# Five edits to a hybrid decoder layer: order of projections, merged matmuls, mask rows, no drain between stages, squares on GpSimd

## The diff under test

- Projections: the retention values (`rv`) are projected among the early rotated projections, and two of the four retention gates (`rg`) take their old place. Weights S4 are loaded second instead of fifth.
- `kvg`: the selected and the window values share their left operand, and one matmul of 256 columns replaces two of 128.
- The matmul on the overlap matrix joins the value product of the compressed branch: its right operand grows from 65 to 97 columns (64 values, 32 overlaps, 1 sum). `ovl` is now kept for each of the four tiles of a sequence.
- The mask of the compressed branch is no longer added by a matmul with the identity: 32 more rows of keys (`later`) and queries (`step`) give it within the score matmul. GpSimd copies these rows at the start of each tile.
- The drain at the end of a branch is left out but for the last one of a tile; the top-k step follows the last compressed branch step.
- The square after the relu moves from ScalarE to GpSimd, with two relu buffers.

```diff
     c["c_sin"] = np.concatenate([sin, sin, sin, sin], 0)
-    cc = np.arange(128)[:, None]
-    tt = np.arange(S)[None, :]
-    c["c_cmpmask"] = np.where((16 * cc + 31 <= tt) & (cc < 127), 0.0, NEG).astype(np.float32)
+    j = np.arange(32)
+    c["c_step"] = ((np.arange(CH)[None, :] + 1) // 16 == j[:, None]).astype(np.float32)
+    hidden = np.arange(128)[None, None, :] > 32 * np.arange(NCH_FULL)[None, :, None] + j[:, None, None] - 2
+    c["c_later"] = np.where(hidden, NEG, 0.0).astype(np.float32)
     k = np.arange(128)[:, None]
...
     ovl[:127, 32] = 1.0
-    c["c_ovl"] = ovl
+    there = np.arange(128)[:, None] <= 32 * np.arange(NCH_FULL)[None, :] + 30
+    c["c_ovl"] = np.where(there[:, :, None], ovl[:, None, :], 0.0).astype(np.float32)
     t = np.arange(S)
...
         vcmpT = sb("vcmpT", [64, 2, 128], BF16)
-        vcmp_aug = sb("vcmp_aug", [128, 2, 66], BF16)
+        vcmp_aug = sb("vcmp_aug", [128, 2, 98], BF16)
         state = sb("state", [64, 4, 128], F32)
...
         for n in range(NT):
-            keys += [(n, k) for k in ("S0", "S1", "S2", "S3", "S4", "S5", "CK", "CV")]
+            keys += [(n, k) for k in ("S0", "S4", "S1", "S2", "S3", "S5", "CK", "CV")]
             keys += ffn_keys(n - 1) if n > 0 else []
...
                             pushed += 1
-                            final = stage == "s" and r == 3 and kt == kts[-1]
-                            flush = final or (stage != "s" and r == 3 and kt == kts[-1])
-                            while len(pend) > (0 if flush else 2):
+                            final = stage == "s" and g == 1 and r == 3 and kt == kts[-1]
+                            while len(pend) > (0 if final else 2):
                                 stg, g_, r_, kt_, first, last = pend.pop(0)
...
                                     yield ("branch", n, g_, r_, stg)
+                                    if stg == "c" and r_ == 3:
+                                        yield ("topk", n, g_)
                                     if pieces:
...
                                 yield pieces.pop()
-                    if stage == "c":
-                        yield ("topk", n, g)
                     if stage == "w":
...
                     yield ("rope_norm", n, k - 1)
+                    if k in (1, 2, 3, 5):
+                        yield ("rv", n, (1, 2, 3, 5).index(k))
+                        if k == 5:
+                            yield ("wfree", (n, "S4"))
                     if 7 <= k < 11:
...
                     if k >= 11:
-                        yield ("rv", n, 2 * (k - 11))
-                        yield ("rv", n, 2 * (k - 11) + 1)
-                        if k == 12:
-                            yield ("wfree", (n, "S4"))
+                        yield ("rg", n, k - 11)
                     yield ("rope", n, k - 2)
...
                 for t in range(4):
-                    yield ("rg", n, t)
+                    if t >= 2:
+                        yield ("rg", n, t)
                     if n > 0:
...
                     for kc in range(8):
-                        pe.matmul(bank[7][:, 0:128], T8[0][:, kc, ts_], w[:, kc, 128:256],
-                                  start=kc == 0, stop=kc == 7, skip_group_check=True)
-                    for kc in range(8):
-                        pe.matmul(bank[7][:, 128:256], T8[0][:, kc, ts_], w[:, kc, 384:512],
+                        pe.matmul(bank[7][:, 0:256].rearrange("p (v d) -> p v d", v=2), T8[0][:, kc, ts_],
+                                  w[:, kc, :].rearrange("p (v two d) -> p v two d", v=2, two=2)[:, :, 1],
                                   start=kc == 0, stop=kc == 7, skip_group_check=True)
...
                     pe.wait_ge(*tok["w", (n, "S4")])
-                    b = (7, 0, 2, 1)[t]
+                    b = 7
                     pe.wait_ge(*evac[b])
...
                     w = wslot((n, "S5"), "p (kc n) -> p kc n", kc=8)
-                    b = ring("A")
+                    b = (7, 0, 2, 1)[t]
                     pe.wait_ge(*tok["w", (n, "S5")])
...
                             pe.wait_ge(*tok["kcmp", n, g])
+                            pe.wait_ge(*tok["cmp_rows", n])
                             pe.wait_ge(*tok["roped", n, 6])
                         pe.wait_ge(*evac[b])
-                        pe.matmul(bank[b], kcmpT[:, g, :], QT[:, hq, :], start=True, stop=False,
-                                  skip_group_check=True)
-                        mm = pe.matmul(bank[b], ident, cmpmask[:, t0:t0 + CH], start=False, stop=True,
+                        mm = pe.matmul(bank[b], kcmpT[:, g, :], QT[:, hq, :], start=True, stop=True,
                                        skip_group_check=True)
...
                     b = tok["acc", n, g, r]
-                    o3 = bank[b][:, 0:260].rearrange("p (q e) -> p q e", q=4)
+                    e = 97 if kind == "c_pv" else 65
+                    o3 = bank[b][:, 0:4 * e].rearrange("p (q e) -> p q e", q=4)
                     pe.wait_ge(*tok["exp", (n, g, r, kt), kind[0]])
...
                     for k_, qa, qb, c0 in parts:
-                        v = {"c": vcmp_aug[:, g, 0:65], "w": vw_aug[:, k_, g, 0:65], "s": vs_aug[:, k_, g, 0:65]}
+                        v = {"c": vcmp_aug[:, g, 0:97], "w": vw_aug[:, k_, g, 0:65], "s": vs_aug[:, k_, g, 0:65]}
                         for qs in range(qa, qb + 1):
...
                                            skip_group_check=True)
-                    if kind == "c_pv":
-                        b2 = ring("A")
-                        pe.wait_ge(*evac[b2])
-                        psl3 = bank[b2][:, 0:132].rearrange("p (q e) -> p q e", q=4)
-                        for qs in range(4):
-                            mm = pe.matmul(psl3[:, qs, :], pt[:, qs * 128:(qs + 1) * 128], ovl, start=qs == 0,
-                                           stop=qs == 3, skip_group_check=True)
-                        tok["psl", n, g, r] = b2
                     mm.then_inc(*up("pe_pv"))
...
                     act.wait_ge(*ready)
-                    act.wait_ge(*at("act_up"))
-                    act.activation(relu_t, bank[b], AF.Relu).then_inc(*up("act_up"))
-                    evac[b] = at("act_up")
-                    act.wait_ge(*at("act_up"))
-                    if fs == 0 and ("actT_read", fc % 4) in tok:
-                        act.wait_ge(*tok["actT_read", fc % 4])
-                    act.activation(actT[fc % 4][:, fs, :], relu_t, AF.Square).then_inc(*up("act_up"))
-                    tok["actT", n, fc] = at("act_up")
+                    if ("relu_read", fs % 2) in tok:
+                        act.wait_ge(*tok["relu_read", fs % 2])
+                    act.activation(relu_t[fs % 2], bank[b], AF.Relu).then_inc(*up("act_up"))
+                    evac[b] = tok["relu", n, fc, fs] = at("act_up")
                 yield
...
                     dve.wait_ge(*tok["pv", n, g, r])
-                    dve.tensor_scalar(rd[x], o3[:, :, 64], 1e-30, None, ALU.max).then_inc(*up("dve_branch"))
+                    dve.tensor_scalar(rd[x], o3[:, :, e - 1], 1e-30, None, ALU.max).then_inc(*up("dve_branch"))
                     dve.wait_ge(*at("dve_branch"))
...
                     if stage == "c":
-                        b2 = tok["psl", n, g, r]
-                        psl3 = bank[b2][:, 0:132].rearrange("p (q e) -> p q e", q=4)
                         dve.tensor_tensor(dst, o3[:, :, 0:64], scale, ALU.mult).then_inc(*up("dve_branch"))
+                        dve.tensor_tensor(sctmp, o3[:, :, 64:96], rdi[x].unsqueeze(2).broadcast_to([128, 4, 32]),
+                                          ALU.mult).then_inc(*up("dve_branch"))
                         evac[b] = at("dve_branch")
-                        dve.tensor_tensor(sctmp, psl3[:, :, 0:32], rdi[x].unsqueeze(2).broadcast_to([128, 4, 32]),
-                                          ALU.mult).then_inc(*up("dve_branch"))
-                        evac[b2] = at("dve_branch")
                         dve.wait_ge(*at("dve_branch"))
...
                 elif kind == "consts":
-                    for i in range(2):
-                        keep(i)
+                    pool.wait_ge(*tok["const", 0])
+                    pool.wait_ge(*tok["init"])
+                elif kind == "tail":
+                    _, n = st
+                    ci = n % NCH
+                    if n > 0:
+                        pool.wait_ge(*tok["branches", n - 1])
+                    for g in range(2):
+                        a = pool.tensor_copy(vcmp_aug[:, g, 64:97], ovl[:, ci, :])
+                    a.then_inc(*up("pool_rows"))
+                    pool.wait_ge(*at("pool_rows"))
+                    for g in range(2):
+                        pool.tensor_copy(kcmpT[64:96, g, :], later[64:96, ci, :])
+                    for hq in range(8):
+                        a = pool.tensor_copy(QT[64:96, hq, :], step[64:96])
+                    a.then_inc(*up("pool_rows"))
```

(33 more changed lines are left out.)

## The program it belongs to

```python
xn = rms_norm(x, ln1_w)
q, kc, vc, ks, vs, kw, vw, gates, rq, rk, rv, rg = split(xn @ w_in)
# NSA: 8 query heads, 2 KV heads, head dim 64; q and all k normed and rotated
k_cmp, v_cmp = compress(kc), compress(vc)        # 127 blocks of 32 tokens, stride 16
p_cmp = masked_softmax(q @ k_cmp.T / 8, block_end <= pos)
o_cmp = p_cmp @ v_cmp
p_slc = (p_cmp @ overlap).sum(heads of the KV head)  # score of 32 blocks of 64 tokens
sel = top_k(forced or p_slc, 8)                  # first, own and previous block forced
o_sel, o_win = attend(q, ks, vs, sel), attend(q, kw, vw, last 256 tokens)
o_nsa = g0 * o_cmp + g1 * o_sel + g2 * o_win
# retention: 4 heads, chunks of 128, decayed state, group norm
o_ret = silu(rg) * group_norm(retention(rope(rq), rope(rk), rv))
h = x + concat(o_nsa, o_ret) @ w_out
y = h + square(relu(rms_norm(h, ln2_w) @ w_up)) @ w_down
```

## Baseline

| | |
|---|---|
| time, median of 3 runs | 2209.9 us (2207.5 to 2211.84) |
| profiled execution's own time | 2216.74 us |
| its span | 2215.6 us |
| TensorE matmul busy | 1910.8 us, 86% |
| VectorE busy | 1091.0 us, 49% |
| ScalarE busy | 1171.8 us, 53% |
| GpSimd busy | 45.9 us, 2% |

### Its profile

How to read it: one execution, slowest core, us unless ns; L and a number is a source line. 1 busy time by engine, 2 the same in 40 slices (tenths; PEclk the granted TensorE clock), 3 DMA queues, 4 the chain that set the end, 5 groups by cost and what they waited for, 6 DMA issues and landing times.

```text
span 2215.6 us, 44754 instructions; the slowest of 8 cores (2191.7 to 2215.6 us)
## 1 busy us (share of the span) xinstructions
PE 1910.8 (86%) x14192; PEld 1014.8 (46%) x14192; DVE 1091.0 (49%) x2810; ACT 1171.8 (53%) x2321; POOL 45.9 (2%) x70
## 2 busy tenths in 40 slices
PE   3556888898899987989898988989889998899899
PEld 1244444454454444545454544545444544455444
DVE  5546644438444374433745565444744447443312
ACT  3235555545665445765564455654576544666451
POOL 2100011100000000000000000000000000000000
PEclk9856999999999998999999999999999999999999
DMA  9970399984332541223442344224432253222533
GB/s 181 168 172 2 98 178 197 184 250 144 140 109 83 181 168 54 104 87 126 155 177 96 146 163 168 105 96 170 153 114 107 78 199 135 77 77 78 190 139 127
DMA packets 74845, 297.96 MB, mean 134 GB/s; under 512 B 8896, under 2 KB 29504, under 8 KB 49024
## 3 DMA queue, kind: packets, MB, share of 16 engines
q1 hardware_dynamic: 42912, 240.55, 30.8%
q0 software_dynamic: 31712, 54.56, 13.3%
HBM read 279.39 MB, written 43.52 MB: 146 GB/s over the span
## 4 chain that ended last, share of the span: by engine, by line
PE 62%; DVE 11%; DMA 10%; ACT 8%; issue 8%; DVEq 0%; ACTq 0%; POOL 0%; SPq 0%; POOLq 0%
PE pb L776 19%; PE pb L760 16%; PE pb L635 6%; PE pb L664 4%; PE pb L744 3%; DMA kept<-sb_WS 2%; PE pb L540 2%; PE pb L485 2%; PE pb L552 2%; DMA sb_WS<-w_in 2%; DMA sb_WS<-w_up 2%; DMA sb_WS<-w_down 2%; ACT sb_PT L896 2%; PE pb L469 2%; DVE sb_xh L1170 1%
## 5 line engine op out<-in xcount | busy, mean ns | idle before, releaser
L896 ACT ACTIVATE sb_PT<-pb 128x512 bf16<-128x512 f32 (+2 forms) x880 | 441.3, 547 | 324.8 <-PE pb L664 187.8
L760 PE MATMUL pb<-sb_T,sb_WS 128*128 128x512 bf16 x2048 | 502.0, 393 | 26.2 <-DVE sb_state L1142 4.4
L776 PE MATMUL pb<-sb_WS,sb_actT 128*128 128x512 bf16 x2048 | 482.3, 382 | 7.7 <-DMA sb_WS<-w_down 4.0
L1178 DVE TENSOR_TENSOR sb_xh<-sb_xh,pb 128x512 f32<-128x512 f32 x256 | 175.2, 686 | 385.8 <-PE pb L776 384.8
L760 PEld LDWEIGHTS pb<-sb_T,sb_WS 128*128 128x128 bf16 x2048 | 195.6, 100 | 258.4 <-issue 70.6
L776 PEld LDWEIGHTS pb<-sb_WS,sb_actT 128*128 128x128 bf16 x2048 | 194.7, 98 | 223.0 <-issue 16.9
L930 ACT ACTIVATE sb_relu_t<-pb 128x512 f32<-128x512 f32 x256 | 152.7, 597 | 199.0 <-PE pb L760 197.0
L635 PE MATMUL pb<-sb_QT,sb_ksT 96*128 96x512 bf16 (+3 forms) x640 | 211.3, 355 | 10.0 <-ACT sb_QT L904 5.4
L664 PEld LDWEIGHTS pb<-sb_vs_aug,sb_PT 128*128 128x128 bf16 x2176 | 129.4, 98 | 111.7 <-issue 35.7
L935 ACT ACTIVATE sb_actT<-sb_relu_t 128x512 bf16<-128x512 f32 x256 | 161.3, 630 | 27.4 <-ACT sb_relu_t L930 0.8
L664 PE MATMUL pb<-sb_vs_aug,sb_PT 128*128 128x65 bf16 x2176 | 159.9, 194 | 16.8 <-ACT sb_PT L896 16.3
(11 more groups left out here) (170 smaller groups left out, 2311.6 us busy)
## 6 DMA issues: line engine op xcount, KB each, us to landing
sb_WS<-kept SPq DMA_DIRECT2D x175, 1024.0 KB, 6.0
kept<-sb_WS POOLq DMA_DIRECT2D x25, 1024.0 KB, 12.8
sb_xh<-x SPq DMA_DIRECT2D x32, 512.0 KB, 5.4
out<-sb_xh SPq DMA_DIRECT2D x32, 512.0 KB, 3.2
sb_xs<-x SPq DMA_DIRECT2D x28, 512.0 KB, 4.9
sb_WS<-w_up POOLq DMA_DIRECT2D x8, 1024.0 KB, 20.9
sb_WS<-w_down POOLq DMA_DIRECT2D x8, 1024.0 KB, 18.5
sb_WS<-w_in POOLq DMA_DIRECT2D x5, 1024.0 KB, 23.5
```

The source lines that it names most:

```text
L760: mm = pe.matmul(bank[b], w[:, kc, fs * 128:(fs + 1) * 128], T8[1][:, kc, :], start=kc == 0, stop=kc == 7, skip_group_check=True)
L776: mm = pe.matmul(bank[b], actT[fc % 4][:, fs, t * 128:(t + 1) * 128], w[:, fs, nh * 512:(nh + 1) * 512], start=fc % 2 == 0 and fs == 0, st ...
L896: act.activation(PT[slot][:, lo:hi], bank[b][:, lo:hi], AF.Exp, scale=0.125).then_inc(*up("act_exp"))
L1178: dve.tensor_tensor(dst, dst, bank[b], ALU.add).then_inc(*up("dve_res"))
```

## Measured

Slower: a run takes 0.68% more time than it did.

The changed kernel took 2222 to 2226 us against 2209.9 us; the ratio is 1.0068, 95% interval 1.005 to 1.0086. Some executions fell into a slower state, in which the cores of a die ran at a lower granted clock (2335 us and 2383 us for the changed kernel); ratios here compare the others only.

A forecast was written before the change was run, and what follows sets the result against it. The prediction took TensorE, busy for 86% of the span, to bound the kernel; gains of 20 + 13 + 8 + 22 + 25 + 14 less 15 us gave 87 us, so 2123 us, range 2085 to 2165.

The forecast's parts named there:

- The order of the projections: Rotation stage: two value and two gate projections fill TensorE's 38.0 us of waits for VectorE; 22 us gained.
- Mask, overlap and values: Matmul time: mask matmuls gone, 20 us; overlap columns moved into another matmul, 13; `kvg` value groups merged, 8.
- No drain: Value products waiting for exponentials, 35.9 us, close to the 48 flushes: five of six go, 25 us gained.
- The bank: Window scores: of 16.5 us waiting for the overlap bank, no longer used, 14 us go.
- The squares: ScalarE loses 161 us, hardly making TensorE wait; on GpSimd they queue behind FFN weight waits, charged 15 us.
- The rival that was named: TensorE stands for all 97 us of GpSimd's FFN weight waits, idle time moves to next releaser: 2266 us; slower 0.07.

## Review

### Why the prediction was wrong

It forecast 87 us less; measured were 15 more. The order of the projections, counted as a gain of 22 us, was a loss of some 42, and most of the other gains were sized too high.

**The main cause: the order of the projections.** The prediction took TensorE's waits in the rotation stage, 38 us, for room in which value and gate projections could be put, worth 22 us, while it noted itself that VectorE is nearly full there. In a stage that VectorE paces, work put into TensorE's waits is free only if nothing that feeds VectorE stands behind it. Each value projection of 1.9 us stood ahead of a projection and its norm; in the tile read, VectorE took 14.6 us instead of 10.3 from its first norm product to its fourth, and its chain ended 4.3 us late. At that end only two gate projections were left instead of four, and transposes whose bank the last rotation still held stood before them: TensorE waited up to 5.3 us in each of the 7 later tiles, 36.7 us in all, and then ran at half clock (in the tile read, the granted clock was 0.50 for the eight gate matmuls behind the wait, against 1.00 before the change). Projections rose from 373.6 to 409.9 us over 7 tiles. With the old order put back alone the kernel took 2183 us, 42 us below the changed one and 1.2% below the kernel before; with the early values kept and the last gates put ahead of the transposes, so that they fill the wait, it took 2189 us. The late chain thus costs mostly through the empty wait behind it. The first tile adds 7 us between the changed order and the old one. There TensorE waited 33.0 us for weights to land, against 23.6 with the old order (mean of the 8 cores), 13.5 of it at the first gates, which stand earlier now; no run tried this alone.

**The other terms: gains that were sized by TensorE's own rows.** Without the reorder, 65 us were forecast (20 mask, 13 overlap, 8 values, 25 drain, 14 bank, less 15 for the squares), and 27 came.

- *Mask, overlap and values, 41 us.* What goes was taken from the busy time of rows, which includes the tail that the next group overlaps, while what comes was priced at 0.22 us for 512 columns. From start to start, the mask matmuls held TensorE for 0.21 to 0.22 us each, 14 us in all; overlap and value product as one save 0.06 us of 0.23, some 4 us in 64; one value group in place of two saves 0.02 us of 0.90, under 1 us in 32. At full clock that is under 20 us, if it counted in full. The mask's part does not seem to count: with a matmul of the same length added in that place, 64 in all or 14 us, the merged stage grew by 0.3 us. That was tried in the changed kernel with the old order; the mask was not put back by itself, and neither were the overlap columns or the value groups.
- *No drain, 25 us.* With the drain put back, beside the old order, the kernel took 2197 us instead of 2183: it brought 14 us.
- *The bank, 14 us.* The window scores no longer wait for the overlap's bank (16.5 us), but they draw their banks from the same ring as the retention products and the transposes. With the old order put back alone, the window and selected scores waited 42.7 us for other engines, against 34.9 before the change (mean of the 8 cores): 21.8 of it for the state update, 9.2 for transposed rows. As far as these waits show, the idle time moved to the next holder of a bank.

So the compressed branch is not bound by TensorE: while waits for exponentials fell from 36 to 11 us, those for the retention state and the inner product, behind VectorE, rose (with the old order, 22.9 and 21.5 us against 4.9 and 14.4), and the granted clock was 0.95 against 0.96. What makes these two waits so long stays open: neither the squares' place, the drain, nor more matmul time took them back.

**The squares: right that ScalarE's relief is worth little, wrong in the charge.** The squares queued behind weight loads in the second tile were charged 15 us; with the squares back on ScalarE the kernel took 1.0074 of the time before, against 1.0068. GpSimd did stretch VectorE's small products (40.6 us of busy time in all), which lay outside the prediction, and this cost nothing that can be measured either.

**The rival that was named** (TensorE standing for GpSimd's 97 us of weight waits, and idle time moving to the next releaser) has its side right, but not its price: the weight waits came to 46 us, and moving the squares off GpSimd changed nothing. Idle time did move, as at the bank. The loss itself came from the order of the projections, which had no chance of its own in the prediction.

### What to carry to other kernels

In a stage paced by another engine, look at what each piece of filler stands in front of, not only at the waits it fills: put it behind the operations that start the pacing engine's chain, and keep enough of it for that chain's end. A wait that is filled at one place comes back where the pacing engine's result is next needed, so count the stage from end to end before booking a gain. Price what goes and what comes by the same measure, from one start to the next, and not by the busy time of rows. Doubling a matmul is a cheap way to ask whether more of its time counts at all.

### What the runs showed of the hardware

A VectorE product of 128x4 with both operands in SBUF took 0.90, 0.76 and 0.55 us instead of 0.17 while a GpSimd square of 1.04 us ran, and ended within 0.02 us of it; its mean over the kernel was 262 ns, and 167 ns with the squares on ScalarE. That agrees with the Trainium skill, "SBUF — State Buffer", section "SBUF: two separate sides": VectorE instructions with two SBUF inputs and GpSimd's share a port pair that one of them holds for its whole instruction. VectorE's products with one operand in PSUM (L1080, 425 ns) kept their length.

A matmul of 512 columns is listed with 0.38 us, and the next one started 0.21 us after it. Sixteen matmuls of 128 columns held TensorE for 0.90 us and eight of 256 for 0.88: at equal columns, half the number gained almost nothing.
